# Sparse attention: mask and maximum in one VectorE operation a head, value sums copied out of PSUM once

**Profiler page.** One profiled execution on the slowest core, in us unless ns is written; L12 is line 12 of the kernel. 1 busy time (PEld: TensorE's weight loads), 2 busy tenths in 40 slices (PEclk: granted clock), 3 DMA queues, 4 the chain that ended last, 5 costly groups with the idle time before them and its releaser, 6 DMA issues. The chain is left out here.

```text
span 3446.0 us, 48856 instructions
## 1 busy us (share of the span) xinstructions
PE 3238.6 (94%) x20104; PEld 1916.8 (56%) x20104; DVE 1872.5 (54%) x3138; ACT 1297.4 (38%) x2344; POOL 67.8 (2%) x116
## 2 busy tenths in 40 slices
PE   6998989999999999999999988899998988899998
PEld 3565746756656465747555454364445465564444
DVE  5237667565634637666565486553334356654334
ACT  3234444344432325444444352342223235543222
POOL 0000001100000000001000000000000000000000
PEclk9999999999999999999999999999999998899999
DMA  7311111121122211110312322222223200022322
GB/s 292 147 50 38 38 42 47 46 67 47 41 95 77 93 64 60 38 66 31 98 61 86 106 97 73 82 90 99 101 93 121 86 26 1 1 74 98 101 92 89
DMA packets 48412, 263.16 MB, mean 76 GB/s; under 512 B 5784, under 2 KB 9496, under 8 KB 27584
## 3 DMA queue, kind: packets, MB, share of 16 engines
q1 hardware_dynamic: 47616, 256.89, 21.7%
q10 hardware_dynamic: 576, 3.15, 0.2%
HBM read 253.62 MB, written 4.19 MB: 75 GB/s over the span
## 5 line engine op out<-in xcount | busy, mean ns | idle before, releaser
L313 PE MATMUL banks<-h_sb,wsplit_sb 128*128 128x512 f16 (+2 forms) x8256 | 1610.5, 349 | 42.4 <-PEq L86 13.7
L313 PEld LDWEIGHTS banks<-h_sb,wsplit_sb 128*128 128x128 f16 x8256 | 794.7, 98 | 776.0 <-issue 126.5
L298 DVE SCALAR_TENSOR_TENSOR wsplit_sb<-ring_sb,wsplit_sb 128x1024 f16<-128x1024 f32 (+2 forms) x428 | 471.2, 1114 | 437.9 <-ACT wsplit_sb L288 435.7
L288 ACT ACTIVATE wsplit_sb<-ring_sb 128x1024 f16<-128x1024 f32 (+2 forms) x428 | 405.7, 962 | 629.6 <-PE banks L313 614.2
L313 PE MATMUL banks<-quads,wsplit_sb 128*128 128x512 f16 (+2 forms) x3300 | 595.1, 338 | 4.0 <-PEq L86 4.0
L313 PEld LDWEIGHTS banks<-quads,wsplit_sb 128*128 128x128 f16 x3300 | 321.1, 98 | 256.2 <-issue 17.0
L313 PE MATMUL banks<-wsplit_sb,h_sb 128*128 128x256 f16 x2112 | 248.4, 275 | 0.0
L313 PEld LDWEIGHTS banks<-wsplit_sb,h_sb 128*128 128x128 f16 x2112 | 206.4, 99 | 37.1 <-issue 10.4
L532 ACT ACTIVATE quads<-banks 128x256 f32<-128x256 f32 (+2 forms) x214 | 98.5, 462 | 316.4 <-PE banks L313 315.9
L619 PE MATMUL banks<-quads 64*128 64x256 f32 (+3 forms) x432 | 112.8, 510 | 1.8 <-PEq L86 1.6
L642 PE MATMUL banks<-work_sb,quads 128*128 128x128 f32 x832 | 106.8, 276 | 0.3 <-ACT work_sb L674 0.3
(11 more groups left out here) (328 smaller groups left out, 3177.9 us busy)
## 6 DMA issues: line engine op xcount, KB each, us to landing
ring_sb<-in_w_in SPq DMA_DIRECT2D x52, 1024.0 KB, 4.8
ring_sb<-in_w_ffn SPq DMA_DIRECT2D x44, 1024.0 KB, 4.8
ring_sb<-in_w_merge SPq DMA_DIRECT2D x48, 768.0 KB, 4.4
ring_sb<-in_w_ffn SPq DMA_DIRECT2D x32, 704.0 KB, 4.0
quads<-in_w_mod SPq DMA_DIRECT2D x12, 1024.0 KB, 26.1
x_sb<-in_w_mod SPq DMA_DIRECT2D x12, 1024.0 KB, 7.3
ring_sb<-in_w_ab SPq DMA_DIRECT2D x12, 1024.0 KB, 4.9
ring_sb<-in_w_nsa SPq DMA_DIRECT2D x10, 1024.0 KB, 4.9
```

The lines of the kernel that those rows point to most:

```text
L288: act.activation(m.wsplit[:, s, 0, half * n:half * n + n], m.ring[:, s, half * n:half * n + n], ACT.Copy, scale=WSCALE).then_inc(w.hi[s], 1)
L298: dve.scalar_tensor_tensor(m.wsplit[:, s, 1, half * n:half * n + n], m.ring[:, s, half * n:half * n + n], WSCALE, m.wsplit[:, s, 0, half * ...
L313: mm = pe.matmul(p.bank, *p.terms(k, pw, px), start=(p.opens and k == 0 and z == 0), stop=(p.closes and k == p.depth - 1 and z == 2))
```

**Old kernel.**

| | before |
|---|---|
| median of 3 runs | 3449.0 us |
| profiled execution, its span | 3446.0 us |
| TensorE (PE) busy over the span | 3238.6 us (94%) |
| VectorE (DVE) busy | 1872.5 us (54%) |
| ScalarE (ACT) busy | 1297.4 us (38%) |
| GpSimd (POOL) busy | 67.8 us (2%) |
| 20 us of the sparse stage (2861 to 2881 us): PE, DVE, ACT | 16.74, 12.78, 10.38 us |

**Reference program.**

```python
def nsa(h, w_in, pe_k, k_w1, k_w2, pe_v, v_w1, v_w2, w_out):
    ...
        p_cmp = jnp.where(vis, jax.nn.softmax(jnp.where(vis, s, NEG), axis=-1), 0.0)
        o_cmp = jnp.einsum('bgrqn,bngd->bqgrd', p_cmp.astype(vc.dtype), vc)
    ...
        s = jnp.einsum('bqgrd,bgqkld->bgrqkl', qb, kg).astype(jnp.float32)
        tok = sel[..., None] * SLC_LEN + jnp.arange(SLC_LEN)
        ok = tok <= qpos[:, None, None]
        s = jnp.where(ok[:, :, None], s, NEG).reshape(B, G, Rr, QB, top_k * SLC_LEN)
        p_slc = jax.nn.softmax(s, axis=-1).reshape(B, G, Rr, QB, top_k, SLC_LEN)
        o_slc = jnp.einsum('bgrqkl,bgqkld->bqgrd', p_slc.astype(vg.dtype), vg)
    ...
        s = jnp.einsum('bqgrd,bkgd->bgrqk', qb, kw).astype(jnp.float32)
        p_win = jax.nn.softmax(jnp.where(band, s, NEG), axis=-1)
        o_win = jnp.einsum('bgrqk,bkgd->bqgrd', p_win.astype(vw.dtype), vw)
        gb = lax.dynamic_slice_in_dim(gates, t0, QB, axis=1).reshape(B, QB, G, Rr, 3)
        o = gb[..., 0:1] * o_cmp + gb[..., 1:2] * o_slc + gb[..., 2:3] * o_win
    ...
    return out @ w_out
```

**Patch.** The scores get no mask product any more. One VectorE operation a head adds a mask tile from SBUF to the scores in PSUM, writes the sums to SBUF (`E`) and gives their maximum; two such operations take the place of one reduction over both heads. The exponential reads and writes `E` in SBUF, and the PSUM banks of the scores are released by the maximum and no longer by the exponential. The value sums leave PSUM by one f32 copy of ScalarE into one of two SBUF tiles (`mixed`), which releases bank 6; GpSimd makes the high half from it and VectorE the rest. Transposes, their copies and the values get later turns (2.3 to 3.0, 2.65 to 3.3, 3.1 to 4.0). The mask tile (zeros, and the triangle in its last 128 columns) is made by VectorE at the start.

```diff
--- before.py
+++ after.py
@@ -2537,10 +2537,9 @@
     WTc = p2[:, 8:16, :]
     ce = [m.W[:, u * 4 * NCMP:(u + 1) * 4 * NCMP].rearrange("p (c n) -> p c n", c=4) for u in range(2)]
     cs = [m.W[:, 512 + 16 * u:512 + 16 * u + 16] for u in range(2)]
+    mixed = [m.W[:, 256 + P * u:256 + P * (u + 1)] for u in range(2)]
     gates = m.ngates.rearrange("p (t h j) -> p t h j", t=4, h=16)
-    BF = mybir.dt.bfloat16
-    masks = m.GB[:, 0:P].bitcast(BF)
-    ident, tri = masks[:, 0:P], masks[:, P:2 * P]
+    mask = m.GB[:, 0:S]
     kdup = m.kdup
     order = (0, 3, 1, 2)
     turn = [order.index(t) for t in range(4)]
@@ -2557,26 +2556,22 @@
 
     cmp_at = lambda i: (-4.0, 1.0, 5.0, 9.0)[i] if i < 4 else at(16 * (i // 4 - 1), 5.3 + 3.5 * (i % 4))
     names = ("msk", "sc", "st", "exp", "wa", "tr", "cp", "pv", "hi", "lo",
-             "cs", "cst", "cpre", "cexp", "cw", "ctr", "ccp", "cf", "mx")
+             "cs", "cst", "cpre", "cexp", "cw", "ctr", "ccp", "cf", "mx", "od")
     with stage(nc, *(f"sp_{x}" for x in names)) as (
             block, masked, scored, steps, exp_done, weighted, transposed, copied, valued, hi, lo,
-            c_scored, c_steps, c_pre, c_exp, c_weighted, c_transposed, c_copied, c_first, maxed):
+            c_scored, c_steps, c_pre, c_exp, c_weighted, c_transposed, c_copied, c_first, maxed, out_done):
         stats = lambda u: sm[:, 8 * (u % R):8 * (u % R) + 8]
 
         def scores(pe):
             for u, (g, rp, t, j) in enumerate(units):
                 yield at(u, 0.0)
-                if u == 0:
-                    pe.wait_ge(masked, 2)
                 nk = (t + 1) * P
                 if u >= 2:
-                    pe.wait_ge(exp_done, 2 * (u - 1))
+                    pe.wait_ge(maxed, u - 1)
                 for c in range(2):
                     r = slice(64 * c, 64 * c + 64)
-                    pe.matmul(ps[:, 2 * (u % 2) + c, 0:nk], p2[r, 2 * g + rp, t * P:nk], kdup[r, j * NG + g, 0:nk],
-                              start=True, stop=False, skip_group_check=True)
-                for c in range(2):
-                    out = pe.matmul(ps[:, 2 * (u % 2) + c, t * P:nk], ident, tri, start=False, stop=True, skip_group_check=True)
+                    out = pe.matmul(ps[:, 2 * (u % 2) + c, 0:nk], p2[r, 2 * g + rp, t * P:nk], kdup[r, j * NG + g, 0:nk],
+                                    start=True, stop=True, skip_group_check=True)
                 out.then_inc(scored, 1)
 
         def maxima(dve, step):
@@ -2584,7 +2579,11 @@
                 yield at(u, 0.45)
                 nk, x = (t + 1) * P, stats(u)
                 dve.wait_ge(scored, u + 1)
-                step(dve.tensor_reduce(x[:, 0:2], ps[:, 2 * (u % 2):2 * (u % 2) + 2, 0:nk], AX.X, ALU.max))
+                if u == 0:
+                    dve.wait_ge(masked, 2)
+                for c in range(2):
+                    step(dve.tensor_tensor_reduce(E[u % R][:, c, 0:nk], ps[:, 2 * (u % 2) + c, 0:nk], mask[:, S - nk:S], 1.0, -3.0e38,
+                                                  ALU.add, ALU.max, x[:, c:c + 1]))
                 dve.tensor_scalar(x[:, 2:4], x[:, 0:2], -SCALE64, None, ALU.mult).then_inc(maxed, 1)
 
         def exps(act):
@@ -2592,10 +2591,8 @@
                 yield at(u, 0.95)
                 nk, x = (t + 1) * P, stats(u)
                 act.wait_ge(maxed, u + 1)
-                if u >= R:
-                    act.wait_ge(weighted, u - R + 1)
                 for c in range(2):
-                    act.activation(E[u % R][:, c, 0:nk], ps[:, 2 * (u % 2) + c, 0:nk], ACT.Exp, bias=x[:, 2 + c:3 + c],
+                    act.activation(E[u % R][:, c, 0:nk], E[u % R][:, c, 0:nk], ACT.Exp, bias=x[:, 2 + c:3 + c],
                                    scale=SCALE64, accum_out=x[:, 4 + c:5 + c]).then_inc(exp_done, 1)
 
         def weights(dve, step):
@@ -2614,7 +2611,7 @@
 
         def transposes(pe):
             for u, (g, rp, t, j) in enumerate(units):
-                yield at(u, 2.3)
+                yield at(u, 3.0)
                 pe.wait_ge(weighted, u + 1)
                 pe.wait_ge(copied, u)
                 for c in range(2):
@@ -2626,7 +2623,7 @@
 
         def copies(act):
             for u, (g, rp, t, j) in enumerate(units):
-                yield at(u, 2.65)
+                yield at(u, 3.3)
                 w = 2 * (t + 1) * P
                 act.wait_ge(transposed, u + 1)
                 if u >= R:
@@ -2636,10 +2633,10 @@
 
         def values(pe):
             for u, (g, rp, t, j) in enumerate(units):
-                yield at(u, 3.1)
+                yield at(u, 4.0)
                 if j == 0:
                     pe.wait_ge(c_copied, 4 * g + turn[t] + 1)
-                    pe.wait_ge(lo, u // 2)
+                    pe.wait_ge(out_done, u // 2)
                 pe.wait_ge(copied, u + 1)
                 o = [ps[64 * c:64 * c + 64, 6, 0:P] for c in range(2)]
                 if j == 0:
@@ -2655,19 +2652,26 @@
                                         skip_group_check=True)
                 out.then_inc(valued, 1)
 
-        def highs(act):
+        def outs(act):
+            for p in range(n // 2):
+                yield at(2 * p + 1, 4.6)
+                act.wait_ge(valued, 2 * p + 2)
+                if p >= 2:
+                    act.wait_ge(lo, p - 1)
+                act.activation(mixed[p % 2], ps[:, 6, 0:P], ACT.Copy).then_inc(out_done, 1)
+
+        def highs(gp):
             for p in range(n // 2):
                 g, rp, t, j = units[2 * p]
-                yield at(2 * p + 1, 3.8)
-                act.wait_ge(valued, 2 * p + 2)
-                act.activation(part(m.catsplit, 0, 2 * g + rp, t * P, (t + 1) * P), ps[:, 6, 0:P], ACT.Copy).then_inc(hi, 1)
+                gp.wait_ge(out_done, p + 1)
+                gp.tensor_copy(part(m.catsplit, 0, 2 * g + rp, t * P, (t + 1) * P), mixed[p % 2]).then_inc(hi, 1)
 
         def lows(dve):
             for p in range(n // 2):
                 g, rp, t, j = units[2 * p]
-                yield at(2 * p + 1, 4.1)
+                yield at(2 * p + 1, 5.2)
                 dve.wait_ge(hi, p + 1)
-                dve.tensor_tensor(part(m.catsplit, 1, 2 * g + rp, t * P, (t + 1) * P), ps[:, 6, 0:P],
+                dve.tensor_tensor(part(m.catsplit, 1, 2 * g + rp, t * P, (t + 1) * P), mixed[p % 2],
                                   part(m.catsplit, 0, 2 * g + rp, t * P, (t + 1) * P), ALU.subtract).then_inc(lo, 1)
 
         def cmp_pe(pe):
@@ -2724,10 +2728,10 @@
                     act.wait_ge(valued, 16 * (i // 4 - 2) + 8 + 2 * (i % 4) + 1)
                 act.activation(WTc[0:NCMP, i % 8, :], ps[0:NCMP, 7, :], ACT.Copy).then_inc(c_copied, 1)
 
-        def table(act):
+        def table(dve):
             yield -20.0
-            act.activation(ident, m.ident[:, :], ACT.Copy).then_inc(masked, 1)
-            act.activation(tri, m.tri, ACT.Copy).then_inc(masked, 1)
+            dve.memset(mask[:, 0:S - P], 0.0).then_inc(masked, 1)
+            dve.tensor_copy(mask[:, S - P:S], m.tri).then_inc(masked, 1)
 
         @block.tensor
         def _(pe):
@@ -2735,12 +2739,16 @@
 
         @block.scalar
         def _(act):
-            weave(table(act), exps(act), copies(act), highs(act), cmp_act(act))
+            weave(exps(act), copies(act), outs(act), cmp_act(act))
 
         @block.vector
         def _(dve):
             step = steps_of(dve, steps)
-            weave(maxima(dve, step), weights(dve, step), lows(dve), cmp_dve(dve))
+            weave(table(dve), maxima(dve, step), weights(dve, step), lows(dve), cmp_dve(dve))
+
+        @block.gpsimd
+        def _(gp):
+            highs(gp)
 
 
 def second_block(nc, m, early, late):
```

**Effect.** The edit saved 1.2% of the run time.

The changed kernel takes 3405.19 us, the median of 4 runs (3402.48 to 3408.51), against 3448.76 us before (3448.02 to 3450.97): a ratio of 0.9876, 95% interval 0.9862 to 0.9889. It is 43.6 us faster. The profiled executions differ by 39.3 us (spans of 3406.7 against 3446.0 us; that of the changed kernel is the slowest of its four), and all of that lies in the sparse stage: from TensorE's first product of the compressed scores to its first product of the next stage it lasts 210.86 us after the change and 250.58 us before.

What follows compares the result with a forecast made beforehand. The prediction took TensorE to set the pace in the sparse stage, though not full. Its terms, 14 + 14 + 10 - 7 = 31 us off 3449 us, gave 3418 us, with a range of 3402 to 3439 us.

Steps and rivals of the forecast that it cites:

- The mask products: Sparse stage, TensorE: the 128 mask products show 18.9 us; their removal was counted as 14 us off.
- The hole before the first value product: Sparse stage: TensorE's 20.9 us wait before a pair's first value product, now only for ScalarE's copy; 14 us off.
- Low-clock stretches and shorter holes: Sparse stage, TensorE: with fewer holes and earlier released scores, some low-clock stretches and shorter holes go; 10 us off.
- VectorE's two operations: VectorE, sparse stage: two operations replace one reduction, 0.16 us more a unit, 10 us for 64; about 7 us come back.
- Scores released by the maximum: Sparse stage: release by the maximum, not the exponential, helps remove low-clock stretches and shorter holes; within that term's 10 us.
- The way to the other side: Sparse stage: VectorE becomes the limit, TensorE waits for maxima, clock falls; about 3460 us; slower by over 0.2%: chance 0.10.

**Why the prediction was right in direction and too small.**

The main cause of the 43.6 us: TensorE's first value products of a pair no longer wait for VectorE's low half of the pair before. That wait stood at 20.9 us in the trace before and is 0.0 after. At the end of each of its six longest pieces, of 1.72 or 2.07 us, TensorE's granted clock fell to 0.50 for 6.8 us or so, about 41 us in all, which lost about 20 us more by estimate. The later turns alone brought the kernel to 3408.7 us, the single copy alone to 3416.6 us, both without the fused mask to 3401.2 us, and all three, the change, to 3405.2 us.

- **The mask products, forecast to take 14 us off.** This step failed. The 18.9 us of products did vanish from TensorE, but with the products put back, and turns and copy kept, the kernel took 3401.2 us (3399.8 to 3405.0), not more than the change. The prediction counted the products as work that leaves the path. In this stage TensorE was busy for 215.87 of 250.58 us, but what brought the gain were its waits for VectorE and the clock behind them, and the new operation adds to VectorE's work. The figure of 14 us fits the order of the kernel before, in which the products put off the group behind them by 0.22 us where nothing is waited for, by estimate 14 us over 64 units; with the later turns of the same change it is 0.12 us, 8 us in all. The page "Perfetto Trace Analysis" of the Trainium skill, in "Identifying the Most-Contended Engine", says to improve the most contended engine first and not to judge TensorE by its matmul busy share; its "Optimization Strategy" says to find the gaps on that engine and what releases them. The runs agree with the second: the gap of 20.9 us was worth more than the 18.9 us of products.
- **The hole before the first value product, forecast at 14 us.** Right in its mechanism and too small. Turns and copy together took 47.6 us off (3448.8 to 3401.2 us). In that run the stage has the same 1664 recorded products as before, and is 43.6 us shorter (207.02 against 250.58 us): 20.5 us of idle time, and 23.0 us of busy time, with no product less. The two profiled executions are 48.0 us apart; the other 4 us lie outside the stage, in instructions that are the same.
- **Low-clock stretches and shorter holes, forecast at 10 us.** Right in kind, too small. The mean granted clock of the stage rose from 0.88 to 0.93 in that run; 0.12 of 250.58 us is 30 us, 0.07 of 207.02 us is 14 us, so by estimate about 16 us of the 23.0 are the clock. About 6 of the other 7 fit the mask products, which put off the group behind them by 0.12 in place of 0.22 us in 64 units; no run isolates this. The change itself has 0.89: it closed the hole, but part of the clock's gain was given back at the start of the stage, where the clock is 0.57 up to 2830 us (0.78 before), against 0.96 behind it (0.90 before).
- **VectorE's two operations, forecast at 10 us more work, 7 us of it back.** The durations were right: 689 ns against the 691 ns taken for 512 elements. VectorE has 10.7 us more to do in the stage than with the products (168.05 against 157.37 us) and is busy for 80% of it (168.05 of 210.86 us), as forecast. Not counted was a read of the accumulator behind each operation, 82 ns, 10.5 us in 128 of them; nearly all of it overlaps the operation, since the operations alone (62.4 us) exceed the reductions (52.2 us) by 10.2 of the 10.7 us. The page "VectorE: DVE Perf Modes" of the Trainium skill gives, in "The TRN2 errata — SBUF-src ops pay a fixed extra latency per instruction", (N + 151) / 0.96 ns for a tensor addition in f32, that is 691 ns at 512 elements; the trace's 689 ns for the fused operation agrees. What was wrong is the size of what comes back: within the noise all that the mask products gave, and more where the copy stands alone (5.5 to 10.2 us lost).
- **Scores released by the maximum.** The prediction put this among what closes holes. With the scores waiting for the exponential again the kernel took 3402.1 us (3399.4 to 3403.9): it is worth nothing.
- **The way to the other side**, VectorE becoming the limit and TensorE waiting for maxima in every unit, did not come. VectorE reached 18.32 us of 20 in a stretch, but the changed kernel shows no wait of TensorE for a maximum; what is left is 11.1 us for the weights of the compressed branch.

The total of 31 us against 43.6 us thus came out too small from two errors that partly cancel: about 14 us credited to the mask (less 7 given back) that it did not earn, and about 24 us credited to the hole, the release and the clock, which brought 44 us in the stage. That the time lies inside the range of 3402 to 3439 us is partly luck.

**What to carry to other kernels.**

In a pipeline of engines that each run a fixed order, look first for the buffer that is released by the last of several readers and at what that reader's engine does before it: here 36 to 40 us came from five numbers in the order alone, 28 to 32 us from one copy that frees the bank early, and 44 to 48 us from both. Moving work off the busiest engine onto the one that it waits for can be worth nothing, even when the busy time moved is 18.9 us. A group's busy time is not what its removal gives: ask how much later the group behind it begins (here 0.22 or 0.12 us, by the order, for two products with 0.28 us of busy time). Where a change has several parts, run each alone and each undone: two parts that close the same hole look small when undone (7.7 us for the copy) and large when done alone (28 to 32 us).

**What the runs showed that was not expected.**

With the later turns and the single copy, and the mask products kept, TensorE had 23.0 us less busy time for the same 1664 products. The time between two products of a group doubles when the clock falls (16 value products in 1.98 against 1.09 us), and in the kernel before it fell at the end of each of six waits of 1.72 or 2.07 us. The length of a wait alone doesn't decide it. In the changed kernel the wait of 1.81 us that ends at 2851.67 us, for the compressed weights, left the clock at 1.00 (first line), while with the value sums read twice it fell to 0.50 1.5 to 2.3 us behind three waits of 1.3 us. Behind the wait of 1.95 us that ends at 2947.67 us, for the same weights, two groups still ran at full pace and then 8 transposes took 1.97 us instead of 1.09 us, as TensorE's part of its timeline shows. What decides between these stays open.

```profile
2851.70:2858.00 6.30, 6.30 (x61) 4.16 (x61) 5.40 (x26) 4.35 (x11) 0.00 (x0) 1.00 0.00 0
```

```profile
2947.67 0.62 PE L2695 MATMUL banks<-ident_sb,W_sb 128*31 128x128 f32 x4 [1.95 <-DVE W_sb L2718]
2948.22 0.92 PE L2573 MATMUL banks<-quads 64*128 64x384 f32 x4
2949.07 1.97 PE L2620 MATMUL banks<-ident_sb,quads 128*128 128x128 f32 x8
```
